# Half products for the projections of a sparse attention layer, with VectorE's sums ahead of each head's search rounds

## What was changed

The three 512-column projections of the sparse layer (iq, z, q) are made by the seven half products too, for two blocks at a time: `SparseIn` becomes a subclass of `Halved`, with three groups of 256 + 256 columns. One group of a pair costs seven half products of two units each; VectorE adds five times (`combine`) and ScalarE copies twice (`first`, `second`). The 264 columns of ckv, iw and ik stay plain (`plain`). The iq of blocks 0 and 1 is not made, as before. Weight pieces come from memory through the ring of six slots that the delta layer used, 512 KB each, in place of resident weights. The sums of weight quarters are made in blocks 0 to 11 of the delta layer (`sum_later`) and stored; the row sums of each pair are stored by the delta layer and read again. In the sparse layer VectorE's `combine` calls stand after the maximum of each head and ahead of its search rounds. `normalise_ckv` moves from head 2 to head 3.

```diff
-class SparseIn:
+class SparseIn(Halved):
...
+        groups = [Group(self.raw, (a, a + 256), sums, 256 * g, 256, a != S_Z) for g, a in enumerate((S_IQ, S_Z, S_QB))]
+        self.counted(sem, "s", ring, groups, 1, 7 * (3 * BLOCKS // 2 - 1))
...
+    def load_pair(self, eng, m):
+
+        turned_d, sums_d = self.sources_d
+        if m:
+            eng.wait_ge(*self.made.upto(7 * self.group(m, 0) - 1))
+            eng.wait_ge(*self.plain_made.upto(2 * m - 1))
+        eng.dma_start(self.hT[:], turned_d[2 * m]).then_inc(self.rows_in.sem, 16)
+        eng.dma_start(self.row_sums, sums_d[m]).then_inc(self.rows_in.sem, 16)
+        eng.dma_start(self.hT_odd[:], turned_d[2 * m + 1]).then_inc(self.rows_in.sem, 16)
...
     def unit(self, pe, bank, n, u):
...
+        grp = self.groups[g]
         if u == 0:
             pe.wait_ge(self.ring_in[n % len(self.ring)].sem, 16 * (n // len(self.ring) + 1))
...
+            if k == 0 and self.bank_waits(group, g):
+                pe.wait_ge(*self.added.upto(group - 1, 4))
+            if k == 1 and self.bank_waits(group, g):
+                pe.wait_ge(*self.added.upto(group - 1, 5))
             if k == 2:
                 pe.wait_ge(*self.copied.upto(group, 1))
             if k == 3:
                 pe.wait_ge(*self.added.upto(group, 1))
...
+    def plain(self, pe, banks, i):
...
+        for k in range(KT):
+            pe.matmul(to[:, 0:P], self.W_plain[:, k, O_IK:O_IK + P], source[:, k * P:(k + 1) * P],
+                      start=(k == 0), stop=(k == KT - 1))
+        for k in range(KT):
+            m = pe.matmul(to[:, P:2 * P + IDX_HEADS], source[:, k * P:(k + 1) * P],
+                          self.W_plain[:, k, O_CKV:O_CKV + P + IDX_HEADS], start=(k == 0), stop=(k == KT - 1))
+        m.then_inc(*self.plain_made.inc())
```

The delta layer, VectorE (both parts in each of its blocks 0 to 11), and the filler of its last three blocks:

```diff
+            def sum_later(i, part):
+                w11, w12, w21, w22 = (later[:, n].rearrange("p k c -> p (k c)") for n in range(4))
+                if part == 0:
+                    dve.wait_ge(*later_in.upto(i))
+                    dve.tensor_tensor(w12, w12, w11, ALU.subtract).then_inc(*later_part.inc())
+                    dve.wait_ge(*later_part.upto(i, 1))
+                    dve.tensor_tensor(w22, w22, w12, ALU.subtract).then_inc(*later_part.inc())
+                else:
+                    dve.wait_ge(*later_part.upto(i, 2))
+                    dve.tensor_tensor(w11, w22, w11, ALU.subtract).then_inc(*later_part.inc())
+                    dve.tensor_tensor(w21, w21, w22, ALU.subtract).then_inc(*o.inc())
+                    dve.wait_ge(*later_part.upto(i, 3))
+                    o.settle()
+                    dve.sem_inc(later_summed.sem, 1)
...
+    def tail_pieces(self, i):
+
+        if i < BLOCKS - 3:
+            return []
+        z, q = ([[(7 * g + k, u)] for k in range(7) for u in range(2)] for g in range(2))
+        if i == BLOCKS - 3:
+            return [[]] * 4 + z[0:8] + [[("plain", 0)], [], z[8] + z[9]]
+        if i == BLOCKS - 2:
+            return z[10:14] + q[0:8] + [[("plain", 1)], [], q[8] + q[9]]
+        return [[("latent", 0)] + q[10]] + q[11:14] + [[]] * 5 + [[("latent", 1)]]
```

The sparse layer (TensorE's places, then SyncE, ScalarE and VectorE):

```diff
+        EVEN = dict(h0=((0, 0), (0, 1)), h1=((0, 2), (0, 3)), h2="plain", h3=((0, 4), (0, 5)), mixed=((0, 6),), turned=((1, 0),),
+                    early=((1, 1),), mid=((1, 2),), late=((1, 3),))
+        ODD = dict(h0="plain", h1=((1, 4), (1, 5)), h2=((1, 6), (2, 0)), h3=((2, 1), (2, 2)), mixed=((2, 3),), turned=((2, 4),),
+                   early=((2, 5),), mid=((2, 6),), late=())
...
-                        project(i + 2, 0, (0, 1, 2))
+                        project(i, "h0")
...
-                    elif h == 1:
-                        project(i + 2, 0, (3,))
-                        project(i + 2, 1)
-                    elif h == 2:
-                        project(i + 2, 2, (0, 1))
                     else:
-                        project(i + 2, 2, (2, 3))
+                        project(i, f"h{h}")
...
-                        project(i + 2, 3, (0, 1))
+                        project(i, "mixed")
...
-                        project(i + 2, 3, (2, 3))
+                        project(i, "turned")
                         pe.wait_ge(*ob_ready.upto(i))
...
+                project(i, "early")
                 if i == HELD:
...
                     pe.matmul(bank[4][0:1, 0:2], ones[:], bad[:], start=True, stop=True).then_inc(*nbad_made.inc())
+                project(i, "mid")
...
                 mix(i, mixed, 2 * KT)
+                project(i, "late")
...
-                    sp.wait_ge(*proj_ready.upto(i + 2))
-                    own.h_first.load(sp, i + 3)
+                numbers = numbers_of(i)
+                if numbers:
+                    own.follow(sp, numbers[0], numbers[-1] + 1)
+                if numbers and i % 2 and i + 3 < BLOCKS:
+                    own.load_pair(sp, (i + 3) // 2)
...
+                    if groups and even and h < 2:
+                        (own.first, own.second)[h](act, bank, groups[0])
+                    if groups and not even and h > 1:
+                        (own.first, own.second)[h - 2](act, bank, groups[2])
+                    if groups and h == (2 if even else 0):
+                        own.keep_plain(act, o, bank, i + 2, eps)
...
-                project(i + 2, 3)
+                if groups and even:
+                    own.first(act, bank, groups[1])
+                    own.second(act, bank, groups[1])
...
+                    sums = {0: [(0, 0)], 1: [(0, 1)], 3: [(0, 2), (0, 3)]} if even else \
+                        {0: [(1, 1)], 1: [(1, 2), (1, 3)], 2: [(1, 4)], 3: [(2, 0)]}
+                    for g, n in sums.get(h, []) if groups else []:
+                        own.combine(dve, bank, groups[g], n)
                     if searched:
                         if h == 0:
                             start_search(j)
                         search(j, h)
-                    if h == 2:
+                    if h == 3:
                         normalise_ckv(i + 2)
...
+                for g, n in (((0, 4),) if even else ((2, 1), (2, 2))) if groups else ():
+                    own.combine(dve, bank, groups[g], n)
                 if searched:
                     choose(j)
...
+                for g, n in (((1, 0),) if even else ((2, 3), (2, 4))) if groups else ():
+                    own.combine(dve, bank, groups[g], n)
                 scores = scored[i + 2] if i + 2 < BLOCKS else 0
                 weigh(range(scores))
```

More of the change, by code:

```diff
@@ L95, in __init__ @@
         self.q = 1 - p
[L98 to L122, removed]
 class Angles:
@@ L139, with counted @@
 class Halved:
     KINDS = ((0, 0), 3, (1, 0), 0, 1, 2, (1, 1))
[L143 to L151, removed]
+    def counted(self, sem, name, ring, groups, skip, total):
+        self.ring, self.groups, self.skip, self.total = ring, groups, skip, total
+        self.ring_in = [Signal(sem(f"{name}_ring{n}")) for n in range(len(ring))]
@@ L153, in place, with take @@
+    def take(self, hT, second, sums):
         self.a11, self.a12, self.a21, self.a22 = hT[:, 0:512], hT[:, 512:D], second[:, 0:512], second[:, 512:D]
         self.s1, self.s2, self.s3, self.s4 = (sums[:, n, :] for n in range(4))
[L155 to L158, removed]
@@ L160, in width, with signals, group @@
-    def width(self, g):
-        return ZH if g == 2 else 384
+    def signals(self, sem, name):
+        self.made, self.copied, self.added = (Signal(sem(name + "made")), Signal(sem(name + "copied"), 2),
+                                              Signal(sem(name + "added"), 5))
+    def group(self, m, g):
+        return 3 * m + g - self.skip
     def load(self, eng, n):
         group, k = divmod(n, 7)
-        g, slots = group % 3, len(self.ring)
-        w, kind = self.width(g), self.KINDS[k]
+        grp, slots = self.groups[(group + self.skip) % 3], len(self.ring)
@@ L180, in load_rows @@
[L180 to L193, removed]
@@ L195, in units @@
-    def units(self, m):
-        return [(7 * (3 * m + g) + k, u) for g in range(3) for k in range(7) for u in range(self.UNITS[g])]
+        dst = self.ring[n % slots][:, 0:4 * grp.width].rearrange("p (k n) -> p k n", k=4)
+        eng.dma_start(dst, grp.source(self.KINDS[k])).then_inc(self.ring_in[n % slots].sem, 16)
     def unit(self, pe, bank, n, u):
         group, k = divmod(n, 7)
-        m, g = divmod(group, 3)
+        m, g = divmod(group + self.skip, 3)
+        grp = self.groups[g]
@@ L225, in unit @@
         opens = k in (0, 1, 4)
-        if g == 2:
+        if not grp.turned:
             for kk in (2 * u, 2 * u + 1):
@@ L234, in unit @@
                                  skip_group_check=True)
-        if u == self.UNITS[g] - 1:
+        if u == grp.units - 1:
             made.then_inc(*self.made.inc())
[L238 to L245, removed]
-    def frm(self, bank, group, k):
[L249 to L259, removed]
+    def frm(self, bank, group, k):
```

(110 more changed lines are left out.)

361 lines of the change are left out of this document (181 added, 180 removed).

## What the kernel has to compute

```python
def second_block(x, c, w_ada, b_ada, g_pre, w_in, ...):
        h = rmsnorm(x, g_pre[layer]) * (1.0 + scale[:, None, :]) + shift[:, None, :]
        proj = h @ w_in[layer]
        (qkv_a, z_a, b_a, a_a, q_b, ckv, z_b, iq, ik, iw) = jnp.split(proj, list(SPLIT_OFFSETS), axis=-1)
        o_a = gated_deltanet(qkv_a, z_a, b_a, a_a, ...)
        o_b = dsa_sparse_attention(q_b, ckv, iq, ik, iw, g_kv[layer], w_uv[layer], rel_bias, z_b)
        mix = jnp.concatenate([o_a, o_b], axis=-1) @ w_out[layer]
        x = x + gate[:, None, :] * rmsnorm(mix, g_post[layer])

# dsa_sparse_attention, for each block of 128 queries (16 blocks)
        rel = jnp.einsum('bqhd,bsd->bqhs', iqb, ik)
        score = jnp.einsum('bqh,bqhs->bqs', iwb, jax.nn.relu(rel))
        _, sel = lax.top_k(score, k_top)          # 256 keys
        logits = jnp.einsum('bqhr,bqkr->bqhk', qb, kv_sel) * (R_KV ** -0.5) + bias
        p = jax.nn.softmax(logits, axis=-1)
        return jnp.einsum('bqhk,bqkr->bqhr', p, kv_sel)
```

## Where the time went without the edit

| what | value |
| --- | --- |
| time, median of three runs | 3947.33 us (3946.09 to 3952.06) |
| time of the profiled execution | 3948.43 us |
| its span | 3946.7 us |
| TensorE busy | 3770.0 us, 96% of the span |
| VectorE busy | 2639.0 us, 67% |
| ScalarE busy | 1415.3 us, 36% |
| granted TensorE clock, mean | 0.987 |
| read from memory | 417.52 MB |
| first product with the sparse layer's output weights (L3041) | at 2813.1 us |

### Its profile

The page is one execution under the profiler, slowest core; times in us unless marked ns, Lnnn a source line. Parts: engine busy times, 40 slices in busy tenths (PEclk is TensorE's granted clock), DMA queues, the critical chain, the costliest instruction groups (busy, mean ns, idle before and its releaser), DMA issues. The chain is left out here.

```text
span 3946.7 us, 59935 instructions
## 1 busy us (share of the span) xinstructions
PE 3770.0 (96%) x22882; PEld 2611.7 (66%) x22882; DVE 2639.0 (67%) x4914; ACT 1415.3 (36%) x3129; POOL 945.2 (24%) x574
## 2 busy tenths in 40 slices
PE   8999999999899999998999999988999999999987
PEld 5565565566566666665888888876666666666644
DVE  5566565565677777775466676664356777787885
ACT  1232232222111111112344444443344555665563
POOL 0354354344244333332122222212000000000000
PEclk9999999999999999999999999989999999999999
DMA  7433333333656655634855555540210000000000
GB/s 258 147 127 136 144 129 133 135 133 129 205 163 173 173 166 167 188 119 145 271 172 172 172 166 166 162 153 18 76 38 25 33 25 20 33 20 20 19 3 30
DMA packets 371745, 469.89 MB, mean 119 GB/s; under 512 B 125125, under 2 KB 274954, under 8 KB 371338
## 3 DMA queue, kind: packets, MB, share of 16 engines
q1 hardware_dynamic: 371466, 466.04, 36.3%
HBM read 417.52 MB, written 48.47 MB: 118 GB/s over the span
## 5 line engine op out<-in xcount | busy, mean ns | idle before, releaser
L447 PE MATMUL e_ps<-arena 128*128 128x386 f32 (+1 forms) x1960 | 654.4, 487 | 3.9 <-DMA arena<-l_w_in 1.8
L447 PEld LDWEIGHTS e_ps<-arena 128*128 128x128 f32 x1960 | 364.8, 191 | 248.9 <-issue 19.8
L447 PE MATMUL o_ps<-arena 128*128 128x320 f32 x1624 | 462.7, 436 | 16.5 <-PEq L67 3.9
L447 PEld LDWEIGHTS o_ps<-arena 128*128 128x128 f32 x1624 | 301.3, 191 | 147.0 <-issue 18.1
L3041 PE MATMUL s_ps<-s_w_out,arena 128*128 128x512 f32 x512 | 242.8, 612 | 0.0
L2836 PE MATMUL s_ps<-hT_in,arena 128*128 128x128 f32 x2016 | 235.9, 276 | 0.0
L2836 PEld LDWEIGHTS s_ps<-hT_in,arena 128*128 128x128 f32 x2016 | 232.0, 193 | 2.4 <-issue 1.4
L839 PE MATMUL e_ps<-e_w_out,e_gt 128*128 128x512 f32 x512 | 223.8, 595 | 0.0
L1411 PE MATMUL o_ps<-o_w_out,o_gt 128*128 128x512 f32 x512 | 222.3, 592 | 0.0
L3283 ACT ACTIVATE s_Lg<-s_ps 128x512 f32<-128x512 f32 (+3 forms) x304 | 145.8, 547 | 171.8 <-PE s_ps L3156 150.6
L3493 DVE SCALAR_TENSOR_TENSOR s_acc<-s_Lg,arena,s_acc 128x512 f32<-128x512 f32 (+3 forms) x266 | 167.7, 680 | 54.0 <-ACT s_Lg L3283 49.9
(11 more groups left out here) (588 smaller groups left out, 7324.2 us busy)
## 6 DMA issues: line engine op xcount, KB each, us to landing
arena<-l_w_in SPq DMA_DIRECT2D x48, 1024.0 KB, 7.8
arena<-weight_sums SPq DMA_DIRECT2D x64, 768.0 KB, 5.7
arena<-w_in SPq DMA_DIRECT2D x48, 768.0 KB, 4.6
arena<-l_w_in SPq DMA_DIRECT2D x32, 1040.0 KB, 8.2
xb<-x SPq DMA_DIRECT2D x64, 512.0 KB, 7.1
arena<-l_w_in SPq DMA_DIRECT2D x16, 1544.0 KB, 9.1
arena<-l_w_in SPq DMA_DIRECT2D x16, 1280.0 KB, 7.7
arena<-weight_sums SPq DMA_DIRECT2D x32, 520.0 KB, 3.5
```

The lines of the kernel that those rows point to most:

```text
L447: m = pe.matmul(bank[(g + k) % 2][:, 0:self.n], rows[:, kk * P:(kk + 1) * P], cols[:, kk, :], start=(kk == 0 and k in (0, 1, 4)), stop=(kk ...
```

## On the chip

The kernel now needs 1.1% more time.

The kernel after takes 3990.0 us, median of four runs (3987.07 to 3994.5), against 3946.71 us for the kernel before on the same chip: a ratio of 1.0107, 95% interval 1.0091 to 1.0123. It is slower by 43 us. The profiled execution spans 3992.7 us, against 3946.7.

A forecast was written before the change was run, and what follows sets the result against it. The prediction took TensorE to bound the sparse layer. TensorE spared 39 us, less 20 us of costs (8, 4, 5 and 3), gave -19 us and 3928 us, range 3906 to 3950.

The forecast's parts named there:

- TensorE bounds the sparse layer: From about 2,780 us to the end, TensorE sets the pace with small idle time, though VectorE fills up towards the last blocks.
- TensorE is spared 39 us: Sparse-layer projections: 311 us of old products removed, 272 us of half products added, so TensorE does 39 us less.
- the 272 forecast for the half products: Sparse-layer half products on TensorE: 183 us at 1.87 us each plus 88 us for z at 1.8 us each.
- VectorE's 42 us of sums have room in blocks 0 to 8: Five sums a group, 0.4 us each, 42 us, in a VectorE queue that waits 70.7 us for logits.
- Late blocks give back 8 us in the heads: TensorE's head filler shrinks from about 19 to 14 us a block, so VectorE paces late blocks: 8 us lost.
- the moved waits at the transposes cost 3: At the transposes, waits move to the shorter filler of TensorE: 3 us lost.
- Streamed weights cost 4 us at the start: Block 0's weight pieces, now streamed, queue behind the load of the output weights: 4 us lost.
- the preparation in the delta layer 5: VectorE prepares weight sums in twelve delta blocks, some 1.5 us each, mostly hidden: 5 us lost.
- The strongest way to the other side: From block 8, sums and TensorE's waits cost 5 us a block over six, late weights too: about 3,970 us; slower 0.12.

## Looking back

### Why the prediction was wrong

The prediction said faster, 3928 us (3906 to 3950); the kernel took 3990.0 us, 43 us more than before. In what follows the "heads" of a block are its stretch from the last output-weight or score product of the block before to the first output transpose, the "transposes" run from there to the second output transposes, and the "tail" from there to the block's last output-weight or score product.

**The main cause of the outcome.** The change put two things where the layer has no room for them. First, VectorE's sums stand ahead of its search rounds and wait there for half products that TensorE has not made yet. With only this order turned around, the sums behind the search, the kernel took 3972.25 us, 22 us less than the kernel after, which is half of the 43 us. Two such waits a block and nothing else, added to the kernel before, cost 25.6 us. Second, projection work left the heads for the tail of the block. In the heads a path through VectorE and ScalarE was as long as TensorE's, so they got no shorter; in the tail TensorE has hardly any idle time (14.8 us in 370.8 us before), so there the work cost its full length. Moving the old, unchanged pieces in that way, and nothing else, cost 55.0 us. The kernel after moves somewhat less and has 15 us less TensorE work in the layer (1084.2 us before, 1068.8 after, from 2781 us on), so that about 21 us remain when the order of the sums is put right. In the trace of that run the tail is 46 us longer than before, the transposes 27 us shorter and the heads 5 us longer, so most of what remains lies where the moved filler stands; how it divides between the filler and VectorE's work was not run by itself. The clock is a small part at most: TensorE was granted 1.2 GHz for 32 us of the layer before, 58 us after and 41 us with the old pieces moved, and half the clock for 26 us more is 13 us of work at most. Why it fell more often was not run; in one such place it fell after 2.98 us in which TensorE stood idle.

Point by point:

1. *TensorE bounds the sparse layer.* This was the step that failed first. Its idle time before was small, and the prediction took that for a bound of the whole layer. In the tail and mostly at the transposes TensorE was the limit. In the heads it was one of two limits of nearly the same length, the other being the search rounds that go to and fro between VectorE and ScalarE: with the old pieces moved, 4 us less of TensorE's work in each block's heads, they were 526.7 us long against 526.8. So work taken out there saved nothing. The page of the profile before showed TensorE busy 96% and its weight loads 66%. The Trainium skill says in "Perfetto Trace Analysis", § Identifying the Most-Contended Engine, that matmul busy time is not a good measure of how close a kernel is to its roofline. What misled here was another thing, which neither of the two shares shows: each is an average over stages with different limits.

2. *TensorE is spared 39 us.* By busy time the projections gave 19 us, and all of TensorE's work in the layer 15 us: a turned half product shows 1.99 us and not 1.87, one of z 1.98 and not 1.8. The single product was sized rightly. From its first product to the start of the next instruction a turned half product took 1.79 us (median), half of the 3.57 us of the two tiles before, and one of z 1.73 us, half of 3.44. About 5 of the 20 us between the 272 forecast for the half products and the 292 of their busy time are records that overlap the next instruction, since the same work now stands in 112 stretches and not 84; about 5 more are half products under the lower clock.

3. *VectorE's 42 us of sums have room in blocks 0 to 8, because VectorE waits there for logits.* The size was right (0.42 us each), and the work alone is cheap: with 38 us of it left out and its waits kept, only 12.5 us came back. The 70.7 us of waiting for logits were read wrongly: that is the sum for the whole layer, and only 23.6 of them lie in blocks 0 to 8. The part that cost time is the place. Idle time at one instruction is no room for a wait at another one ahead of the critical search. In one block VectorE stood 4.26 us at a sum, some 1.6 of them for the lower clock of TensorE, and began the search rounds behind it only then; the Trainium skill, "PSUM — Partial Sum Buffer", § Engine vs sequencer instructions, puts it as "ScalarE/VectorE/GpSimdE queues are strict FIFO", and by that rule, too, a sum ahead of the search holds the search. The trace agrees.

4. *Late blocks give back 8 us in the heads, and the moved waits at the transposes cost 3.* The heads became 20 us longer over 14 blocks, and TensorE's idle time at the transposes rose from 0 to 20.5 us. What the prediction left out altogether is that the removed filler came back in the tail: 49 us there.

5. *Streamed weights cost 4 us at the start, the preparation in the delta layer 5.* Both are near zero. The sparse layer starts at the same time within 0.1 us, its first product with the output weights comes 2.9 us earlier than before, and no wait for a DMA stands in TensorE's list for this layer.

6. *The strongest way to the other side, 3970 us: sums in the chain of search rounds.* Its place was right, but it had TensorE waiting for the sums and late weights; the waiting engine was VectorE, and it had no filler that moved to the tail. So it fell short by 20 us. Its terms do not add up to 3970 either: 30 us on top of 3928 are 3958, and with both terms 3988. The outcome that was given the least chance, 0.12, is the one that came.

### What to carry to other kernels

When work on one engine is filler between the stages of a chain through others, its price is set by where it stands: work that leaves a covered place saves nothing there, and the same work in an uncovered place costs its full length. So cut a block into stages before a saving is summed over all of them. Idle time alone does not tell which kind a stage is, as TensorE had only 34 us of it in 527 us of heads that another path held as long; moving the old work and nothing else does. Before a small operation is put ahead of a critical one in an in-order queue, ask when its input is made, not only how long it takes: a sum of 0.42 us kept VectorE waiting for 4.26 us, with the search behind it.

### What the runs showed of the hardware

With 4 us of TensorE's work taken out of each block's heads, their sum over 14 blocks stayed within 0.1 us of 527, although TensorE had been idle only 34 us in them; the heads of single blocks moved by up to 2.1 us either way. The streamed weights raised the share of the DMA engines from 0.07 to 0.41 in the stretch 2900 to 3000 us and did not lengthen VectorE's rows: 680 and 681 ns for the same operation. Busy time depends on how work is cut: eight products of 128 columns show 1.95 us when they stand alone and 1.87 when 16 stand together, though from the first to the next instruction both take 1.79 us for eight. A wait can also cost more than itself: after 2.98 us of idle time TensorE was granted 1.2 GHz for 3.4 us, and the next eight records took 2.07 us in place of 1.16.
